# First sequence's norm by quarters with gates and projections between; new tables for the attention's projection matmuls and divisions

### Which function is being tuned?

```python
ada = jnp.dot(jax.nn.silu(c), w_ada[l]) + b_ada[l]
shift1, scale1, gate1, shift2, scale2, gate2 = jnp.split(ada, 6, axis=-1)
h = modulate(x, norm1_w[l], shift1, scale1)          # rms_norm(x, w) * (1 + scale) + shift
proj = jnp.einsum("bsd,de->bse", h, w_in[l])
mq, mk, mv, mo, mi, mf, fq, fk, fv, ff, ga, gb = jnp.split(proj, split_points, axis=-1)
hm = mlstm_chunkwise(mq, mk, mv, i_pre, m_log_f)      # cumulated gates, running max, scan over chunks
hm = rms_norm(hm, mlstm_norm_w) * sigmoid(mo)
hf = forgetting_attention(rms_norm(fq), rms_norm(fk), fv, fox_log_f)   # 16 heads, causal
merged = sigmoid(ga) * (hm @ w_branch_mlstm) + sigmoid(gb) * (hf @ w_branch_fox)
x = x + gate1 * (merged @ w_out)
h2 = modulate(x, norm2_w[l], shift2, scale2)
u = causal_conv3(h2 @ w_up) + conv_b
x = x + gate2 * ((silu(u_gate) * u_val) @ w_down)
```

### What does the change do?

x of the first sequence is loaded in three lots: tiles 0 to 3 at once, 4 to 7 when the third piece of w_ada has come, and 8 to 15 when the matmuls on w_ada are done. The norm, the modulation and the gate matmuls go by quarters, with the units of the first head between them: on PE the transposes of quarters 1, 2 and 3 come after units 3, 7 and 11, their gate matmuls after units 5, 9 and 13. The order of the units of the first head, the places of the gate transposes and ACT's order in the first sequence follow from it; the second sequence keeps the old order. FILL, INVERT and the distance from reciprocal to product (4 before, now DIVIDE) get new values. The core of the diff:

```diff
@@ -39,15 +39,16 @@
-FIRST = tuple((t, i) for t in range(3) for i in range(6)) + ((3, 0), (3, 1), (0, 6), (3, 2), (3, 3), (1, 6), (3, 4), (3, 5), (2, 6), (3, 6))
+FIRST = (tuple((t, i) for t in range(4) for i in range(6)) + ((0, 6), (1, 6), (2, 6), (3, 6)),
+         tuple((t, i) for t in range(3) for i in range(6)) + ((3, 0), (3, 1), (0, 6), (3, 2), (3, 3), (1, 6), (3, 4), (3, 5), (2, 6), (3, 6)))
 def unit_of(hh, u):
-    return FIRST[u] if hh % 4 == 0 else divmod(u, 7)
+    return FIRST[hh // 4][u] if hh % 4 == 0 else divmod(u, 7)
 def unit_no(hh, t, i):
-    return 28 * hh + (FIRST.index((t, i)) if hh % 4 == 0 else 7 * t + i)
+    return 28 * hh + (FIRST[hh // 4].index((t, i)) if hh % 4 == 0 else 7 * t + i)
 def evicted(hh, t, i):
...
@@ -69,13 +70,14 @@
-FILL = (8, 0, 1, 2, 6, 1, 0, 5, 0, 3, 0, 1, 2, 0, 4, 0, 0, 1, 3, 2, 1, 0, 0, 2, 6, 0, 1, 2, 1, 4, 0, 0, 0, 6, 1, 0, 1, 0, 0, 0)
+FILL = (8, 1, 0, 4, 6, 1, 0, 1, 0, 6, 0, 2, 2, 0, 4, 1, 1, 0, 2, 4, 1, 0, 0, 3, 4, 0, 0, 2, 2, 3, 0, 1, 1, 2, 2, 0, 0, 0, 0, 0)
 FILLED = tuple(itertools.accumulate(FILL))
 UNIT_END = tuple(min(s for s in range(40) if FILLED[s] >= 8 * u + 8) for u in range(8))
-INVERT = (10, 6, 5, 4)
+INVERT = (9, 7, 6, 5)
+DIVIDE = (5, 4, 9, 4)
 def units_at(p, s, lag, pairs=8):
...
@@ -192,10 +194,11 @@
     D0 = R + 86 * KB
-    xs0 = [at(f"xs0{i}", [128, D], F32, R + 4 * KB * i) for i in range(16)]
+    xs0 = [at(f"xs0{i}", [128, D], F32, o + 4 * KB * (i % n)) for o, n, js in ((R + 16 * KB, 4, range(4)), (D0 + 44 * KB, 4, range(4, 8)), (D0, 8, range(8, 16)))
+           for i in js]
     xs1 = [at(f"xs1{i}", [128, D], F32, D0 + (78 + 4 * i) * KB) for i in range(2)]
     xn1 = [at(f"xn1{i}", [128, D], BF16, o) for i, o in enumerate((D0 + 60 * KB, D0 + 62 * KB, R + 80 * KB, R + 82 * KB))]
-    junk1 = at("junk1", [128, D], BF16, R + 64 * KB)
+    junk1 = at("junk1", [128, D], BF16, D0 + 78 * KB)
     junk1b = at("junk1b", [128, D], BF16, D0 + 76 * KB)
     wa1 = [at(f"wa1{i}", [128, KC, 512], BF16, D0 + 8 * KB * i) for i in range(4)]
     tmpc = at("tmpc", [128, 256], F32, R + 78 * KB)
...
@@ -309,31 +312,35 @@
                 ins = e.matmul(o, lhsT=l, rhs=r, start=(i == 0), stop=(i == n - 1))
             return ins
-        def norm1_first():
-            w.wait_ge(sem("a_own"), 1)
-            for j in range(NB):
+        def norm1_first(t):
+            for j in range(4 * t, 4 * t + 4):
                 w.wait_ge(sem("n_xn"), j + 1)
-                w.wait_ge(sem("n_ev"), j - 3)
+                w.wait_ge(sem("n_ev"), j - 2)
                 for c in range(KC):
-                    ins = e.transpose(out=bk(4 + j % 4).bitcast(BF16)[:, c * 128:(c + 1) * 128], in_=xn1[j % 4][:, c * 128:(c + 1) * 128],
+                    ins = e.transpose(out=bk(1 + j % 3).bitcast(BF16)[:, c * 128:(c + 1) * 128], in_=xn1[j % 4][:, c * 128:(c + 1) * 128],
                                       identity=ident_bf[:])
                 ins.then_inc(sem("n_tp"), 1)
-                if j % 4 == 3:
-                    pc = (2, 3, 0, 1)[j // 4]
-                    w.wait_ge(sem(f"ld_wa{pc}"), 16)
-                    for ch in range(4):
-                        gch = (pc * 4 + ch) * 2
-                        last = mm(bk(0)[:, gch:gch + 2], [(wa1[pc][:, k, ch * 128:(ch + 1) * 128], sc[:, k, :]) for k in range(KC)])
+        def ada_first():
+            w.wait_ge(sem("a_own"), 1)
+            for pc in (2, 3, 0, 1):
+                w.wait_ge(sem(f"ld_wa{pc}"), 16)
+                for ch in range(4):
+                    gch = (pc * 4 + ch) * 2
+                    last = mm(bk(0)[:, gch:gch + 2], [(wa1[pc][:, k, ch * 128:(ch + 1) * 128], sc[:, k, :]) for k in range(KC)])
             last.then_inc(sem("ada_mm"), 1)
-        def gates(b):
+        def gates(b, t):
             w.wait_ge(sem("ld_wg"), 48)
             w.wait_ge(sem("wg_z"), 1)
             w.wait_ge(sem("d_ev"), 16 * b - 2)
-            for t in range(4):
-                w.wait_ge(sem("n_sc"), 6 * b + t + 1)
-                mm(bk(4 + t)[0:36, :], [(wg[:, k, :], hT[:, k, t * 512:(t + 1) * 512]) for k in range(KC)]).then_inc(sem("g_mm1"), 1)
+            w.wait_ge(sem("n_sc"), 6 * b + t + 1)
+            if b == 0 and t >= 2:
+                w.wait_ge(sem("g_ex"), t - 1)
+                w.wait_ge(sem("g_ip"), t - 1)
+            mm(bk(4 + t % (2, 4)[b])[0:36, :], [(wg[:, k, :], hT[:, k, t * 512:(t + 1) * 512]) for k in range(KC)]).then_inc(sem("g_mm1"), 1)
         def gate_tp(b, what):
             src, bank = (ipre, 4) if what == "a" else (Xm, 5)
...
@@ -349,8 +356,8 @@
             g = 28 * hh + u
             o = bk(6 + g % 2)
             if u < 2 and h == 0:
-                w.wait_ge(sem("g_ex"), 4 * b + 3 + u)
-                w.wait_ge(sem("g_ip"), 4 * b + 3 + u)
+                w.wait_ge(sem("g_ex"), 7 + u if b == 1 else 0)
+                w.wait_ge(sem("g_ip"), 7 + u if b == 1 else 0)
             elif u < 2:
                 s_, n_ = evicted(hh - 1, *unit_of(hh - 1, 26 + u))
                 w.wait_ge(sem(s_), n_)
...
@@ -416,11 +423,22 @@
             ins.then_inc(sem("m_o"), 1)
         def mlstm(b):
+            if b == 0:
+                norm1_first(0)
+                ada_first()
+                gates(0, 0)
+            else:
+                for t in range(4):
+                    gates(1, t)
             for u in range(28):
                 unit(4 * b, u)
-                if u == 12:
+                if b == 0 and u in (3, 7, 11):
+                    norm1_first((u + 1) // 4)
+                if b == 0 and u in (5, 9, 13):
+                    gates(0, (u - 1) // 4)
+                if u == (19, 12)[b]:
                     gate_tp(b, "a")
-                if u == 14:
+                if u == (23, 14)[b]:
                     gate_tp(b, "x")
             w.wait_ge(sem("g_ax"), 2 * (b + 1))
             w.wait_ge(sem("d_ev"), 16 * b)
...
@@ -704,14 +723,15 @@
             w.wait_ge(sem("n_st"), 16 + k)
             act(junk1b[:], xs1[k % 2][:], AF.Square, accum_out=sum1[:, 1, k:k + 1]).then_inc(sem("n_st"), 1)
-        def gates(b):
-            for t in range(4):
-                ts_ = slice(t * 512, (t + 1) * 512)
-                w.wait_ge(sem("g_mm1"), 4 * b + t + 1)
-                act(spl[:, ts_], bk(4 + t)[0:20, :], AF.Exp, bias=nbf20[:, 0:1], scale=-1.0).then_inc(sem("g_ex"), 1)
-                act(ipre[:, ts_], bk(4 + t)[32:36, :], AF.Identity, bias=bi[:, 0:1]).then_inc(sem("g_ip"), 1)
-            w.wait_ge(sem("g_ex"), 4 * b + 4)
-            act(spl[:], spl[:], AF.Ln, bias=1.0).then_inc(sem("g_sp"), 1)
+        def gates(b, t):
+            ts_ = slice(t * 512, (t + 1) * 512)
+            g_ = bk(4 + t % (2, 4)[b])
+            w.wait_ge(sem("g_mm1"), 4 * b + t + 1)
+            act(spl[:, ts_], g_[0:20, :], AF.Exp, bias=nbf20[:, 0:1], scale=-1.0).then_inc(sem("g_ex"), 1)
+            act(ipre[:, ts_], g_[32:36, :], AF.Identity, bias=bi[:, 0:1]).then_inc(sem("g_ip"), 1)
+            if t == 3:
+                w.wait_ge(sem("g_ex"), 4 * b + 4)
+                act(spl[:], spl[:], AF.Ln, bias=1.0).then_inc(sem("g_sp"), 1)
         def unit(hh, t, i):
...
@@ -762,21 +782,42 @@
             rstd(st[:, VAR, 4 * q:4 * q + 4], st[:, VAR, 4 * q:4 * q + 4], 256).then_inc(sem("m_rv"), 1)
         def mlstm(b):
-            w.wait_ge(sem("st_c"), 64)
-            gates(b)
             hh = 4 * b
-            for t in range(4):
-                for i in range(6):
-                    unit(hh, t, i)
-                    if t == 3 and i in (3, 5):
-                        decay(hh, 2 + i // 5)
-                if t == 1:
-                    w.wait_ge(sem("g_er"), b + 1)
-                    act(Er[:], Er[:], AF.Exp).then_inc(sem("g_ee"), 1)
-                if t == 2:
-                    decay(hh, 0)
-                    decay(hh, 1)
-                    gate_exps(hh)
+            if b == 0:
+                squares(0, 4)
+                gates(0, 0)
+                w.wait_ge(sem("st_c"), 64)
+                for t in range(4):
+                    for i in range(6):
+                        u = 6 * t + i
+                        unit(hh, t, i)
+                        if u in (0, 1, 4, 5, 8, 9):
+                            j0 = 4 + 2 * (0, 1, 4, 5, 8, 9).index(u)
+                            squares(j0, j0 + 2)
+                        if u in (5, 9, 13):
+                            gates(0, (u - 1) // 4)
+                        if u == 21:
+                            w.wait_ge(sem("g_er"), 1)
+                            act(Er[:], Er[:], AF.Exp).then_inc(sem("g_ee"), 1)
+                for t in range(4):
+                    decay(hh, t)
+                    if t == 1:
+                        gate_exps(hh)
+            else:
+                for t in range(4):
+                    gates(1, t)
+                for t in range(4):
+                    for i in range(6):
+                        unit(hh, t, i)
+                        if t == 3 and i in (3, 5):
```

(73 more changed lines are left out.)

### What does the profiler show before the change?

The page is one execution under the profiler, slowest core; times in us unless marked ns, Lnnn a source line. Parts: engine busy times, 40 slices in busy tenths (PEclk is TensorE's granted clock), DMA queues, the critical chain, the costliest instruction groups (busy, mean ns, idle before and its releaser), DMA issues.

```text
span 3114.8 us, 49103 instructions; the slowest of 8 cores (3091.1 to 3114.8 us)
## 1 busy us (share of the span) xinstructions
PE 2963.8 (95%) x15616; PEld 1448.0 (46%) x15616; DVE 1829.2 (59%) x2420; ACT 1583.9 (51%) x2696; POOL 1155.4 (37%) x874
## 2 busy tenths in 40 slices
PE   3999999899899999999999999999999999999998
PEld 2665444444344444444446654444444444444443
DVE  4466577777532368538645656787854325871771
ACT  3555488787522155326325546888873114450650
POOL 3545345454100054334326453444420105442342
PEclk9999999999999999999999999999999999999999
DMA  9656265645365186245355633212104427543213
GB/s 200 111 92 100 34 89 74 94 66 83 58 122 95 55 254 150 91 131 147 108 130 102 126 54 52 37 29 37 29 21 55 60 56 224 138 112 109 82 55 95
DMA packets 313728, 292.56 MB, mean 94 GB/s; under 512 B 156166, under 2 KB 260742, under 8 KB 311318
## 3 DMA queue, kind: packets, MB, share of 16 engines
q0 software_dynamic: 165136, 133.23, 26.1%
q1 hardware_dynamic: 146038, 147.81, 18.1%
q10 hardware_dynamic: 2304, 8.39, 0.9%
HBM read 299.62 MB, written 46.42 MB: 111 GB/s over the span
## 4 chain that ended last, share of the span: by engine, by line
PE 76%; DVE 9%; DMA 5%; issue 4%; POOL 3%; ACT 1%; SPq 1%; DVEq 0%; another core or an unknown queue 0%; POOLq 0%; ACTq 0%
PE bp L309 51%; PE bp L648 10%; PE bp L482 4%; PE bp L464 4%; PE bp L495 4%; DMA Rd<-TB 3%; DVE Rd L1187 3%; DVE qaug L1169 2%; DMA wa<-w_ada 2%; DVE raw L1156 1%; POOL sq L1500 1%; POOL qT L1432 1%; PE bp L415 1%; DVE TA L1179 1%; DVE TB L1180 1%
## 5 line engine op out<-in xcount | busy, mean ns | idle before, releaser
L675 ACT ACTIVATE pT<-bp 128x1024 bf16<-128x1024 f32 (+3 forms) x640 | 551.9, 891 | 104.4 <-PE bp L485 53.1
L482 PE MATMUL bp<-qaug,kaug 70*128 70x512 bf16 (+3 forms) x1280 | 358.5, 349 | 8.8 <-ACT rs L675 2.4
L495 PE MATMUL bp<-pT,VH 128*128 128x512 bf16 (+3 forms) x1280 | 340.8, 347 | 11.2 <-DVE TB L1180 10.9
L1596 POOL TENSOR_TENSOR gT<-cg,cv 128x1024 bf16<-128x1024 f32 x88 | 210.6, 2393 | 313.7 <-DVE cv L1299 313.6
L309 PE MATMUL bp<-hT,wug 128*128 128x512 bf16 x1408 | 319.9, 380 | 4.8 <-DVE cg L1299 4.8
L309 PE MATMUL bp<-hT,wuv 128*128 128x512 bf16 x1408 | 318.3, 379 | 0.0
L648 PE MATMUL bp<-wdn,gT 128*128 128x512 bf16 x1408 | 304.5, 379 | 0.0
L1500 POOL TENSOR_TENSOR sq<-raw 128x512 bf16<-128x512 f32 x120 | 149.7, 1247 | 397.8 <-DVE raw L1156 330.7
L1187 DVE RECIPROCAL Rd<-Rd 128x256 f32<-128x256 f32 x128 | 221.0, 1739 | 35.9 <-DMA Rd<-TB 34.6
L309 PEld LDWEIGHTS bp<-hT,wug 128*128 128x128 bf16 x1408 | 138.0, 98 | 172.7 <-issue 8.4
L309 PEld LDWEIGHTS bp<-hT,wuv 128*128 128x128 bf16 x1408 | 137.8, 98 | 166.1
(11 more groups left out here) (184 smaller groups left out, 5539.9 us busy)
## 6 DMA issues: line engine op xcount, KB each, us to landing
xs<-x SPq DMA_DIRECT2D x48, 512.0 KB, 5.9
wug<-wu_dr POOLq DMA_DIRECT2D x44, 512.0 KB, 4.2
wuv<-wu_dr POOLq DMA_DIRECT2D x44, 512.0 KB, 4.8
out<-x SPq DMA_DIRECT2D x32, 512.0 KB, 5.7
xq<-out SPq DMA_DIRECT2D x32, 512.0 KB, 4.8
out<-ot SPq DMA_DIRECT2D x32, 512.0 KB, 3.1
wa<-w_ada POOLq DMA_DIRECT2D x12, 1024.0 KB, 11.3
wu_dr<-w_up POOLq DMA_DIRECT2D x22, 512.0 KB, 6.1
```

Source lines behind the costliest of these rows:

```text
L482: ins = e.matmul(o[:, qo:512], lhsT=kaug[i2][hd][0:70, i * 128:(i + 1) * 128], rhs=qaug[i2][hd][0:70, 512 * g + qo:512 * g + 512], start=T ...
L495: ins = e.matmul(bk(4 + hd)[:, qo:512], lhsT=va[:, i, 64 * hd:64 * hd + 128], rhs=pT[n % 4][:, hd, qo:512], start=(i == 0), stop=(i == 4 * ...
L675: return e.activation(out=o, in_=i, func=func, **kw)
L1596: done(e.tensor_tensor(out=gT[:, f, :], in0=cg[un % 2][:], in1=cv[un % 2][:], op=ALU.mult), "u_gt")
```

### How long did it take before?

| what | us |
|---|---|
| time, median of 3 runs | 3111.0 (3108.78 to 3118.25) |
| profiled execution, its own time | 3116.38 |
| its span, slowest core (core 1) | 3114.8 |
| spans of the eight cores | 3091.1 to 3114.8 |
| PE busy | 2963.8 (95%) |
| DVE busy | 1829.2 (59%) |
| ACT busy | 1583.9 (51%) |
| POOL busy | 1155.4 (37%) |
| DMA, mean | 94 GB/s |

### What happened to the run time?

Change in run time: +0.44%.

The changed kernel takes 3125.2 us (median of 8 runs) against 3111.2 for the one before: ratio 1.0044, 95% interval 1.0031 to 1.0057. The profiled execution has spans from 3105.5 to 3122.7 us. Slower, by 14 us, where 7 were forecast; the range (3099 to 3134) holds it.

A forecast was written before the change was run, and what follows sets the result against it. TensorE was taken to bound the kernel nearly everywhere. A start later by 13 us and attention waits shorter by 6 gave +7, so 3118 us, a slight loss, range 3099 to 3134.

The forecast's parts named there:

- both of its terms: Start of the kernel: first head's scan about 13 us later; attention: 6 us less waiting.
- The chain starts later and TensorE's units no longer cover it: Start: the serial gate chain starts 15 to 16 us later, with 14 covering units now run before it.
- 2.6 us of idle time ahead of the first mask would be taken up: Gate chain: 2.6 us idle before the first mask absorbs part of the 15 to 16 us later start.
- The first gate matmuls begin at 45: Start: with only four x tiles ahead, gate matmuls begin at 42 to 48 us, say 45, instead of 67.8.
- The four gate groups, 14 units and 12 tiles of transposes take 48: Start, on TensorE: 9.6 for gate groups, 26.5 for units, 11.5 for transposes, together 48 us.
- the forecast end of the last gate matmul, 93: Start: gates begin at 45 and take 48, so they end at 93 us instead of 77.4.
- The tables take 6 off: Attention's 16 head-pair stages: unit ends every five steps ease some waits for squares (36.9) and accumulator copies (10.9), saving 6 us.
- The worry: Attention: group 3's division now comes directly ahead of a square; weighed against the eased waits; no separate size.
- +13 - 6 = +7: Whole kernel: 13 us lost at the start, 6 us gained in attention, net 7 us slower.
- The path to the other side: Attention gains 26 of 47.8, start loses only 9: 3094 us; chance 0.20 for faster by over 0.3%.

### Why was the prediction right, and why both of its terms were too small?

The main cause, outright: the mLSTM's gate chain (exp and ln, two scans over all 2048 positions, the three-way split, then masks and weights) can start only when the gate matmul of the last quarter is done, and that matmul came at 119.9 us instead of 77.0 (medians of the cores). The first exponential of the attention came at 421.0 instead of 380.3, 41 later. In eight kernels it followed the last gate matmul by 301 to 305 us, wherever that stood.

Two parts of the change put that matmul late, and each does so alone. With only the order of gates and units changed, 14 units standing ahead of it and loads and norm left as they were, it came at 103.0 and the kernel lost 26 us (ratio 1.0082). With x in lots and the norm by quarters, but all gate matmuls ahead of the units, it came at 101.8; the first exponential then came 26 late too (406.4). Together they cost 41 and not 52: part of the one delay hides in the other. Against this the attention's new tables won 26 us (ratio 0.9917 as the only change). The sum is about the measured +14.

**"The chain starts later and TensorE's units no longer cover it": right.** In the slowest core TensorE idled 13.95 and 5.80 us for the chain's product of scores and masks. From the last gate matmul to TensorE's first use of that product it took 48 to 51 us in all eight kernels, whether 28 units stood in that stretch or 14; in the kernel before, TensorE waited there for 1.1 us only. Also right was that 2.6 us of idle time ahead of the first mask would be taken up: the last gate matmul ended 44.8 later than before, the second head's second unit began 42 later.

**"The first gate matmuls begin at 45": the step that failed.** Shift and scale, which the modulation needs, did come at 45.4, as 45 assumed. But the weights of the gates landed at 64 and those of the first unit (wq) at 72.3 in the slowest core, and the estimate had looked at x and w_ada alone. Both lie behind w_ada in GpSimd's queue, and the later lots of x were in flight beside them. In the kernel before wq landed at about 71 too (issued at 22.2, 48.9 to landing), hidden behind the norm. Loading x in lots changed which wait stood last, and brought the first unit forward by only 5 us, from 77.4 to 72.5. After the change wq, issued at 22.2, landed at 72.3; tiles 8 to 15 of x, issued by SyncE at 45.3 to 55.5, landed at 55.9 to 71.7, ahead of it. The trace agrees with what the Trainium skill says in "DMA: Bandwidth & Descriptors", section "Queues, rings and completion order": a DMA engine takes turns between the queues that have work for it.

**"The four gate groups, 14 units and 12 tiles of transposes take 48": nearly right.** From the first unit to the end of the last gate matmul it took 49.7 us (72.5 to 122.2). With the first gate's share of the 48 taken off, 2.4, that is 46 expected. So the forecast end of the last gate matmul, 93, was missed by 29, and 25 of them are the late start of the units. The loss at the start was 41 us where 13 was taken.

**What of the 41 stays open.** The order alone costs 26, and the lots and quarters bring the other 15; taken alone they cost 26 as well. With all gates ahead of the units, but lots and quarters kept, the last gate matmul still came at 101.8, or 99.3 with its weights loaded first, and not at 77. In the slowest cores of these two kernels the last tile of x landed at 71 and 77, where it had landed at 44 before the change; quarters followed each other 13 to 18 us apart; and with the weights first the gate matmuls took 14.1 us in all instead of 9.64. Which of the three weighs most stays open. The longest load wait on TensorE, 18.9 us for the gate weights, was not a cause: with these weights loaded first, the last gate matmul came 0.5 us earlier, and the same time was spent in waits for other tiles.

**"The tables take 6 off": right direction, a quarter of the size.** The worry was that some divisions would now stand next to squares. In the profile the waits for squares (GpSimd's, of q and k for their norm) fell from 36.9 to 6.5 us, while those for accumulator copies (VectorE's) rose from 10.9 to 19.4 and those for exponentials from 0.9 to 7.4. The new distribution of the projection matmuls over the steps, with evenly spaced unit ends, gave 16 us alone, and the new places of reciprocals and divisions 10 more on top of it. The 37 us were in plain view, and evenly spaced unit ends should have been given more of them than 6. The three rows of waits fell by 15.4 together; where the other 10 of the 26 lie, no run shows.

**The sum.** +13 - 6 = +7 became +41 - 26 = +15: two terms too small in opposite directions. That the range of 3099 to 3134 held the time is luck: with only the loss as measured the sum would have given 3146, with only the gain as measured 3098, both outside. The path to the other side, a table gain of 26 with a start loss of 9, got its gain right and its loss wrong.

### What carries over to other kernels?

When work is pipelined by parts to start earlier, look for the first operation that needs all parts (here a scan over the whole sequence) and ask when its last input is ready, not its first. Independent work that used to cover a serial chain must stay behind the chain's start: moved ahead of it, it covers nothing. Before crediting an earlier start, list every load the first operations need and where each stands in its queue; and measure independent parts of a change apart, since here a gain of 26 us lay hidden in a loss of 14.

### What did the runs show of the hardware?

After TensorE's waits its matmuls ran slow for a while. In the changed kernel eight matmuls of 512 columns took 3.57 us behind the wait of 5.80 us for the chain, against 1.89 for the next eight. With only the order changed, the slowest core's granted clock was 0.64 of full speed in the stretch of 130 to 165 us, which holds most of its two waits for the chain, against 1.00 in the kernel before. The windows view of the kernel with the order changed, core 3, then of the kernel before, core 1 (columns: length, busy us of PE, PEld, DVE, ACT and POOL, clock, DMA share, GB/s):

```profile
130.00:165.00 35.00, 17.60 (x100) 10.10 (x101) 9.09 (x21) 12.43 (x40) 26.28 (x20) 0.64 0.49 110
```

```profile
130.00:165.00 35.00, 35.00 (x245) 22.78 (x244) 21.56 (x62) 23.05 (x64) 17.69 (x18) 1.00 0.87 130
```

A mean of 0.64 is a mix of the two levels, 1.2 and 2.4 GHz. The trace agrees with the Trainium skill, "TensorE: Matmul & The Clock Gate", section "Part 1: The HAM clock gate (the "warmup" mystery)": the clock falls to half when the array has been idle and returns under work. What the slow matmuls add to the kernel's time was not tried. Behind the chain's waits nothing of it can be seen: from the first use of the chain's product to the first exponential it took 252.2 us before and 251.3 after the change (medians of the cores), and 251 to 255 in all eight kernels.

The clock row doesn't show every slow stretch. The eight gate matmuls at 64.1 us in the changed kernel took 3.57 us as well, but the row of that stretch gives a clock of 1.00 (core 3):

```profile
64.00:68.00 4.00, 3.57 (x8) 1.04 (x8) 0.00 (x0) 0.23 (x1) 0.00 (x0) 1.00 1.07 282
```

So at this kernel's start the length of matmuls of one shape says more than the clock row.
